# Banded attention's first group with four output tiles side by side, the norm's sums at product 26, rotations six products on

## The diff under test

In group 0 the k tile and the first three q tiles are made side by side (four products for each tile of x) in banks 0, 1, 3 and 4; before, it was k and the first q in banks 0 and 1. Their four evacuations stand together, the fourth into t[6]; the norms of the three queries start 2, 6 and 10 products later. The sums of the input's norm stand behind product 26 instead of 10. In both groups a rotation stands six products behind its head's norm instead of four.

```diff
--- before.py
+++ after.py
@@ -355,7 +355,7 @@
         norm_tile(k)
     for k in range(KT):
         norm_square(k)
-    p.later(10, norm_finish)
+    p.later(26, norm_finish)
     p.add("constants")
 
 
@@ -375,32 +375,16 @@
         p.free[src] = p.free.get(src, ()) + (("v_turned", *key),)
 
     def qkv_first(g):
-        banks = {}
-
-        def evac(kind, j):
-            return ("qkv_in", g, kind, j)
-
-        if g == 0:
-            banks = {("k", 0): p.bank(0, 2, evac("k", 0)), ("q", 0): p.bank(0, 2, evac("q", 0))}
-            yield from p.products([("w_k", "w_k", g, banks["k", 0]), ("w_q", "w_q", 4 * g, banks["q", 0])], "mix", ALL_K, a)
-        for kind, j in [("k", 0)] + [("q", j) for j in range(4)] + [("v", 0)]:
-            name, nt = "w_" + kind, 4 * g + j if kind == "q" else g
-            if (kind, j) in banks:
-                b = banks[kind, j][0]
-            else:
-                got = p.bank(0, 2, evac(kind, j))
-                b = got[0]
-                yield from p.products([(name, name, nt, got)], "mix", ALL_K, a)
-            s = p.next_of("qkv", m[0:3]) if kind != "v" else m[7]
-            p.add("qkv_in", g, kind, j, bank=b, buf=s, before=p.take(s), before_bank=(("tile", name, nt),))
-            if kind == "v":
-                p.free[s] = (("qkv_in", g, kind, j),)
-                continue
+
+
+        def evacuate(kind, j, bank, s):
+            p.add("qkv_in", g, kind, j, bank=bank, buf=s, before=p.take(s), before_bank=(("tile", "w_" + kind, 4 * g + j if kind == "q" else g),))
+
+        def head_norm(kind, j, s, at):
             head = (g, kind, j)
             mom = Moment(("head", *head), [p.next_of("head_sq", m[3:5])])
-            mom.square(s, (("qkv_in", *head),), None)
-
-            def norm(mom=mom, s=s, kind=kind, j=j, head=head):
+
+            def norm():
                 got = (2, p.this_bank(2, ("rstd" if kind == "k" else "log", mom.norm)))
                 mom.root(got, 1.0 / HD, RMS_EPS, per_head=True, frees=(("head_scaled", *head),), step=m[5] if kind == "k" else None)
 
@@ -413,8 +397,34 @@
                     rotate(head, s, (("head_scaled", *head),), dst[0], dst[1], dst[2], free, "swap_half", m[6],
                            p.next_of("rot1", t[4:6]))
                 p.later(2, scale)
-                p.later(4, turn)
-            p.later(5 if (kind, j) == ("q", 0) else 2, norm)
+                p.later(6, turn)
+            mom.square(s, (("qkv_in", *head),), None)
+            p.later(at, norm)
+
+        todo = [("k", 0)] + [("q", j) for j in range(4)] + [("v", 0)]
+        if g == 0:
+            banks = [(b, p.this_bank(b, ("qkv_in", g, *todo[i]))) for i, b in enumerate((0, 1, 3, 4))]
+            yield from p.products([("w_" + kind, "w_" + kind, j, got) for (kind, j), got in zip(todo, banks)], "mix", ALL_K, a)
+            homes = [m[0], m[1], m[2], t[6]]
+            for (kind, j), (b, _), s in zip(todo, banks, homes):
+                evacuate(kind, j, b, s)
+            for i, ((kind, j), s) in enumerate(zip(todo, homes)):
+                if i == 0:
+                    head_norm(kind, j, s, 1)
+                else:
+                    p.later(4 * i - 2, lambda kind=kind, j=j, s=s: head_norm(kind, j, s, 2))
+            yield
+            todo = todo[4:]
+        for kind, j in todo:
+            nt = 4 * g + j if kind == "q" else g
+            got = p.bank(0, 2, ("qkv_in", g, kind, j))
+            yield from p.products([("w_" + kind, "w_" + kind, nt, got)], "mix", ALL_K, a)
+            s = p.next_of("qkv", m[0:3]) if kind != "v" else m[7]
+            evacuate(kind, j, got[0], s)
+            if kind == "v":
+                p.free[s] = (("qkv_in", g, kind, j),)
+            else:
+                head_norm(kind, j, s, 2)
             yield
 
     def window_softmax(g, i):
```

## The program it belongs to

```python
h = _rmsnorm(x, g_mix[l])
z = h @ w_in[l]
x_rnn, g_rnn, q, k, v, gate_a, gate_b = jnp.split(z, SPLIT_IDX, axis=-1)

def _sliding_window_attention(q, k, v, q_gain, k_gain, sinks, cos, sin):
    q = _rope(_rmsnorm(q.reshape(B, S, N_Q_HEADS, HEAD_DIM), q_gain), cos, sin)   # 16 heads of 64
    k = _rope(_rmsnorm(k.reshape(B, S, N_KV_HEADS, HEAD_DIM), k_gain), cos, sin)  # 4 heads of 64
    v = v.reshape(B, S, N_KV_HEADS, HEAD_DIM)
    ...
    # blocks of 128 queries against their own and the block before, window 128, with a sink
    m = jnp.maximum(jnp.max(s, axis=-1, keepdims=True), sink)
    e = jnp.exp(s - m)
    probs = e / (jnp.sum(e, axis=-1, keepdims=True) + jnp.exp(sink - m))
```

## Baseline

| | before |
|---|---|
| time, median of 3 runs | 2582.3 us |
| the profiled execution, time | 2579.89 us |
| its span | 2578.6 us |
| TensorE busy | 2390.1 us (93%) |
| VectorE, ScalarE, GpSimd busy | 1122.0, 1057.6, 1109.9 us |
| TensorE busy in 10-20, 20-30, 30-40, 50-60 us | 7.57, 1.64, 9.80, 5.78 us |
| first window scores on TensorE | 78.88 us |

### Profiler output for the unedited kernel

The page is one execution under the profiler, slowest core; times in us unless marked ns, Lnnn a source line. Parts: engine busy times, 40 slices in busy tenths (PEclk is TensorE's granted clock), DMA queues, the critical chain, the costliest instruction groups (busy, mean ns, idle before and its releaser), DMA issues.

```text
span 2578.6 us, 27271 instructions
## 1 busy us (share of the span) xinstructions
PE 2390.1 (93%) x10316; PEld 1875.5 (73%) x10316; DVE 1122.0 (44%) x1890; ACT 1057.6 (41%) x1687; POOL 1109.9 (43%) x551
## 2 busy tenths in 40 slices
PE   5889998999999998997888999999899998999998
PEld 3657876878888875665676888887666666888886
DVE  3667366232231234555654323125466645222135
ACT  4444267433332343444444424235355545323234
POOL 5332355654444455322224535445444434444452
PEclk8999998999999999998998999999999998999999
DMA  3111222323233322111011323332211112323331
GB/s 132 42 33 50 82 74 74 106 90 107 90 99 102 98 89 74 33 54 35 23 33 58 111 90 106 98 101 80 75 50 50 49 58 67 113 91 99 97 98 66
DMA packets 56721, 198.29 MB, mean 77 GB/s; under 512 B 6416, under 2 KB 6928, under 8 KB 56592
## 3 DMA queue, kind: packets, MB, share of 16 engines
q1 hardware_dynamic: 55296, 194.28, 23.9%
q10 hardware_dynamic: 1296, 2.27, 0.2%
HBM read 194.43 MB, written 2.10 MB: 76 GB/s over the span
## 4 chain that ended last, share of the span: by engine, by line
PE 63%; DVE 18%; ACT 10%; POOL 4%; issue 4%; DMA 1%; DVEq 0%; POOLq 0%; ACTq 0%; SPq 0%
PE bank L1187 20%; PE bank L1188 20%; PE bank L1189 20%; POOL w_lo L1845 2%; DVE stats_sb L1710 2%; PE bank L1193 2%; DVE t_tiles L1719 1%; DVE pt_lo L1533 1%; ACT w_hi L1330 1%; DVE t_tiles L1699 1%; ACT t_tiles L1380 1%; ACT pt_hi L1355 1%; PE bank L1231 1%; ACT qk_hi L1355 1%; DVE t_tiles L1724 1%
## 5 line engine op out<-in xcount | busy, mean ns | idle before, releaser
L1845 POOL TENSOR_TENSOR w_lo<-w_raw,w_hi 128x1024 fp32r<-128x1024 f32 x359 | 865.3, 2413 | 1116.4 <-ACT w_hi L1330 1080.1
L1187 PE MATMUL bank<-a_hi,w_hi 128*128 128x512 f32 x1512 | 618.0, 409 | 29.0 <-POOL a_lo L1873 12.7
L1188 PE MATMUL bank<-a_lo,w_hi 128*128 128x512 f32 x1512 | 597.2, 395 | 0.0
L1189 PE MATMUL bank<-a_hi,w_lo 128*128 128x512 f32 x1512 | 597.2, 395 | 0.0
L1187 PE MATMUL bank<-h_hi,w_hi 128*128 128x512 f32 x1296 | 520.0, 401 | 14.2 <-DVE h_lo L1775 5.5
L1188 PE MATMUL bank<-h_lo,w_hi 128*128 128x512 f32 x1296 | 507.7, 392 | 0.0
L1189 PE MATMUL bank<-h_hi,w_lo 128*128 128x512 f32 x1296 | 507.6, 392 | 0.0
L1330 ACT ACTIVATE w_hi<-w_raw 128x1024 fp32r<-128x1024 f32 x339 | 354.8, 1050 | 328.0 <-PE bank L1189 307.4
L1187 PEld LDWEIGHTS bank<-a_hi,w_hi 128*128 128x128 f32 x1512 | 289.2, 191 | 106.4 <-issue 40.7
L1189 PEld LDWEIGHTS bank<-a_hi,w_lo 128*128 128x128 f32 x1512 | 288.7, 191 | 62.1
L1188 PEld LDWEIGHTS bank<-a_lo,w_hi 128*128 128x128 f32 x1512 | 289.5, 191 | 58.9 <-issue 3.9
(11 more groups left out here) (291 smaller groups left out, 2714.3 us busy)
## 6 DMA issues: line engine op xcount, KB each, us to landing
w_raw<-in_weights SPq DMA_DIRECT2D x359, 512.0 KB, 3.5
x_resid<-in_x ACTq DMA_DIRECT2D x8, 256.0 KB, 9.5
out<-x_resid SPq DMA_DIRECT2D x8, 256.0 KB, 2.1
m_tiles<-in_p SPq DMA_DIRECT2D x6, 256.0 KB, 3.2
mats<-in_mats SPq DMA_DIRECT2D x1, 320.0 KB, 8.2
cos_sb<-in_rope SPq DMA_DIRECT2D x1, 256.0 KB, 9.0
sin_sb<-in_rope SPq DMA_DIRECT2D x1, 256.0 KB, 9.6
t_tiles<-in_positions SPq DMA_DIRECT2D x1, 256.0 KB, 4.0
```

The costliest lines, as they stand in the source:

```text
L1187: pe.matmul(out, w_parts[0], x_parts[0], start=start, stop=False)
L1188: pe.matmul(out, w_parts[0], x_parts[1], start=False, stop=False)
L1189: return pe.matmul(out, w_parts[1], x_parts[0], start=False, stop=stop)
L1845: pool.tensor_tensor(lo, raw[:, x % RAW_SLOTS, :], f32(hi), ALU.subtract).then_inc(*up("w_rest", "w_lo", x))
```

## Measured

New time over old: 1.0032, so close to no change.

The changed kernel took 2590.5 us (median of 6 runs, 2587.3 to 2592.4), the kernel before 2582.5 us on the same chip (2577.8 to 2585.3). The ratio is 1.0032, 95% interval 1.0021 to 1.0042: slower by 8 us. The profiled execution took 2590.25 us, with a span of 2588.9 us.

A forecast was written before the change was run, and what follows sets the result against it. The prediction took TensorE's waits for other engines, ahead of the window scores and in group 1, as what the change could shorten. Its terms, -1 -5 +2 = -4 us, gave 2578.3 us, range 2569 to 2587 us.

The forecast's parts named there:

- The early idle time: Before the first window scores, TensorE's idle time stays about 8 us and moves to product 16, since w_lo doesn't move.
- The front stage: Up to the window scores: v tile ends near 70 instead of 78.5 us, late rotations follow, only about 1 us won.
- the 81.57 us of the forecast: Time of the last h_lo before the change, against which the prediction set 80.7 us.
- Two products more between norm and rotation in group 1: Group 1: most of TensorE's 8.7 us of waits for scaled heads goes, part returns as pt_lo waits; -5 us.
- a term of -3 us: Group 1: -5 us for the rotations' waits and +2 us for the last query's rotation in the flush, together.
- this way back: Group 1: part of the gain at rotations returns as waits for pt_lo, since VectorE feeds both; included in the -5 us.
- The last query's rotation in the flush of group 1: After window attention: group 1's last query's rotation now falls into the flush, about +2 us.
- The way to the other side: Group 0's late rotations run slower, scores wait 10 us at low clock, group 1 returns its gain: 2588 us; slower 0.18.

## Review

### Why the prediction was wrong

The forecast was 2578.3 us, 4 us faster; the measured time was 2590.5 us, 8 us slower. The main cause is the place of group 1's rotations, two products later in the list than before. A tile of q, k or v takes eight products and a chunk of weights holds eight, so in this stage each tile begins a chunk. With the norm two products behind its tile and the rotation four behind that, the rotation fell two products short of the border. At six it falls just behind it, and each engine works in the list's order: GpSimd meets the new chunk's w_lo first, 2.4 us long and itself waiting for ScalarE's w_hi. The cosine product waits behind it, VectorE's addition up to 4.5 us for that (14.7 us in all from 82 to 190 us, before 2.1 us), and pt_lo of the window attention, TensorE's next operand, behind the addition. Moving only those rotations in the kernel before took 2590.0 us against 2581.6 us. Keeping them at six, but with the cosine product at its old place, took 2580.8 us against 2580.6 us. At five products, still ahead of the border, that kernel took 2578.4 us against 2580.6 us.

How the collision becomes time can be read in these same two kernels. From the second pair of scores to the first scores of group 1 took 104.3 us with the whole rotation at six and 97.7 us with the cosine product early. TensorE's idle time was 18.9 and 15.6 us, its busy time for the same work 85.4 and 82.0 us, the granted clock 0.90 and 0.93. The longest single wait for pt_lo, at 175 us, was 5.99 us, and from 170 to 180 us the granted clock was 0.70; with the cosine product early the wait at that place was 1.80 us and the clock 1.00. So about half of this difference is waiting and half is slower matmuls. How much the low clock costs by itself wasn't isolated.

Point by point:

- The early idle time would stay 8 us and move to product 16: right. It was 8.36 us, until the third chunk's w_lo; it had been 8.13 us.
- The front stage would win only about 1 us, with the last h_lo near 80.7 us and the second pair of scores waiting some 5 us: right in kind, 1.1 us off. The first pair came 5 us sooner, at 73.8 us, but the second only at 81.8 us behind a wait of 6.24 us, against 80.6 us before (the 81.57 us of the forecast is the second half of that pair). So the stage won nothing and lost about 1 us. The change with group 1's rotations put back to four took 2582.05 us, ratio 1.0005 (0.9995 to 1.0014). By the trace the reason was as told: the late rotations go one after another through three engines, which gives back the 8.3 us by which the v tile is done sooner.
- Two products more between norm and rotation in group 1 would take 5 us off: the step that failed, wrong in sign. It took TensorE's 8.7 us of waits for scaled heads as a question of distance alone, and didn't look at what else each engine's order has between the fourth and the sixth product. Together with the 2 us of the next point it was a term of -3 us; moving only these rotations measured +8.4 us. Without the collision there was little to win: with the cosine product early, no rotation waited any more from 82 to 190 us, and TensorE's waits there were 16.8 instead of 17.4 us, at pt_lo and the probabilities instead. The prediction named this way back but gave it only a part. At five products the stretch took 95.0 instead of 98.8 us in the profiled execution, but the median is only 2.2 us lower, within the noise (ratio 0.9983 to 1.0002).
- The last query's rotation in the flush of group 1 would cost 2 us: of the right kind. The scores wait there 1.15 us for h_lo, a wait that the kernel before doesn't have; the term wasn't measured alone.
- The way to the other side was given as group 0's late rotations and a low clock behind them, ending at 2588 us. The time came near by luck, since the reason didn't hold. The wait was 6.24 and not 10 us. With it filled by other matmuls the granted clock was 1.00 from 70 to 90 us, instead of 0.85 and 0.63, and the kernel still took 2589.1 us.

The Trainium skill, "TensorE: Matmul & The Clock Gate", in the table at its head and under "Architectural detail: the array is 16× 32×32, not 1× 128×128", states that ScalarE, VectorE and GpSimd take their queues strictly in order. By that rule a ready cosine product can't pass a w_lo that waits; the trace agrees, with GpSimd idle for 15.08 us and then doing w_lo first.

### What to carry to other kernels

Before a piece of work is put later, look at every engine that takes part in it, not only at the one that waits, and at what periodic work (here the preparation of each weight chunk) stands between the old and the new place: two products more were two products across a border, and cost 8 us where one cost nothing. More distance isn't always better or worse: in group 0 the changed kernel took 2582.1 us with its rotations at six and 2585.4 us at four (group 1 at four in both), and at four the first query's cosine product stands behind a chunk's w_lo; the two intervals overlap, so this pair is a hint. Where a piece spans several engines, its parts can be placed apart, and the part on the engine with the long periodic operation goes ahead of it. A wait for a busy neighbour can move to that neighbour's next result when it is taken away: here 8.7 us of waits at rotations went, and the sum of TensorE's waits fell by 0.6 us.

### What the runs showed of the hardware

GpSimd took its operations in the order of its list also when the next one had to wait: it stood idle for 15.08 us ahead of a w_lo, while a cosine product of 1.26 us behind it had had its scaled head for 11.0 us when that w_lo began.

Long waits of TensorE and a low granted clock go together here. Behind the wait of 4.39 us at 179.7 us a matmul of 128x512 took 0.63 us, where the same took 0.40 us before it. So a stage in which other engines set the pace can lose twice, by the wait and by slower matmuls behind it: of the 8.1 us that the woven stretch lost, 6.7 us are longer busy time of TensorE. How much of that would have been waiting at the full clock is open. Filling one wait raised the granted clock from 0.63 to 1.00 in 80 to 90 us and shortened the busy time of the stretch by 1.5 us, but 1.2 us came back as waits, and the median moved by only 1.4 us. Windows of equal length don't compare such kernels: from 82 to 190 us the granted clock averaged 0.91 both with the whole rotation at six (2590.0 us) and with the cosine product early (2580.8 us), but over the same work it was 0.90 and 0.93.
